# Division after two copies, a one-column exponential behind each Gelu, gate weights loaded in quarters, and the state-space output's transposes between the key and value projections

**Profile.** One profiled execution on the slowest core, in us unless ns is written; L12 is line 12 of the kernel. 1 busy time (PEld: TensorE's weight loads), 2 busy tenths in 40 slices (PEclk: granted clock), 3 DMA queues, 4 the chain that ended last, 5 costly groups with the idle time before them and its releaser, 6 DMA issues.

```text
span 2038.0 us, 36073 instructions; the slowest of 8 cores (2025.0 to 2038.0 us)
## 1 busy us (share of the span) xinstructions
PE 1920.1 (94%) x11310; PEld 996.5 (49%) x11310; DVE 914.5 (45%) x1962; ACT 828.4 (41%) x1694; POOL 390.6 (19%) x710
## 2 busy tenths in 40 slices
PE   4898888999999998889999999999999999999998
PEld 2565666444445666644444444444444444444443
DVE  4966678544554357754454232322323232322322
ACT  4765567434456656742242132323223132323211
POOL 4867665000003346510000200000000000000000
PEclk8998999999999999999999999999999999999999
DMA  7456557944354777682336982131302121121201
GB/s 187 117 149 161 151 183 187 175 141 140 112 127 101 160 131 190 162 184 93 109 119 110 204 162 73 39 106 32 114 11 83 52 83 63 49 96 32 93 1 63
DMA packets 154583, 231.59 MB, mean 114 GB/s; under 512 B 85792, under 2 KB 109984, under 8 KB 150560
## 3 DMA queue, kind: packets, MB, share of 16 engines
q1 hardware_dynamic: 144256, 182.62, 30.1%
q0 software_dynamic: 10144, 46.67, 13.7%
HBM read 202.27 MB, written 56.85 MB: 127 GB/s over the span
## 4 chain that ended last, share of the span: by engine, by line
PE 77%; DVE 6%; DMA 5%; issue 5%; ACT 5%; POOL 1%; SPq 1%; DVEq 0%; ACTq 0%; POOLq 0%
PE bank L1797 15%; PE bank L1804 15%; PE bank L1834 14%; PE bank L1419 9%; PE bank L873 4%; PE bank L1558 4%; PE bank L673 3%; PE bank L886 2%; PE bank L1536 2%; PE bank L1529 2%; DMA tab<-ssm_tab 2%; DMA xst<-x 1%; PE bank L1522 1%; DVE bank L1153 1%; PE bank L898 1%
## 5 line engine op out<-in xcount | busy, mean ns | idle before, releaser
L1797 PE MATMUL bank<-h2fm,wgu 128*128 128x512 bf16 x1408 | 332.6, 379 | 0.0
L1804 PE MATMUL bank<-h2fm,wgu 128*128 128x512 bf16 x1408 | 332.6, 379 | 0.0
L1775 DVE TENSOR_TENSOR actb<-silu,bank 128x512 bf16<-128x512 f32 x176 | 121.1, 688 | 425.0 <-PE bank L1804 412.2
L1834 PE MATMUL bank<-wd,actb 128*128 128x512 bf16 x1342 | 290.9, 379 | 0.5 <-DVE xr L1755 0.5
L1739 ACT ACTIVATE silu<-bank 128x512 f32<-128x512 f32 x176 | 105.1, 597 | 407.2 <-PE bank L1797 406.9
L1419 PE MATMUL bank<-h_fm,dpw 128*128 128x512 bf16 x1024 | 235.8, 383 | 6.0 <-ACT sA L1572 5.2
L1804 PEld LDWEIGHTS bank<-h2fm,wgu 128*128 128x128 bf16 x1408 | 137.8, 98 | 166.1
L1797 PEld LDWEIGHTS bank<-h2fm,wgu 128*128 128x128 bf16 x1408 | 137.7, 98 | 166.2
L1834 PEld LDWEIGHTS bank<-wd,actb 128*128 128x128 bf16 x1342 | 131.3, 98 | 159.0 <-issue 1.0
L873 PE MATMUL bank<-wg,h_fm 128*128 128x512 bf16 x768 | 189.8, 392 | 3.8 <-DMA wg<-wqkv 2.1
L1058 ACT ACTIVATE prob<-bank,ob 128x256 bf16<-128x256 f32 (+1 forms) x384 | 136.4, 427 | 95.3 <-DVE ob L1153 80.9
(11 more groups left out here) (192 smaller groups left out, 2579.7 us busy)
## 6 DMA issues: line engine op xcount, KB each, us to landing
xst<-x SPq DMA_DIRECT2D x32, 512.0 KB, 6.6
xres<-x SPq DMA_DIRECT2D x32, 512.0 KB, 5.2
x1buf<-xres SPq DMA_DIRECT2D x32, 512.0 KB, 3.9
xf<-x1buf SPq DMA_DIRECT2D x32, 512.0 KB, 4.6
xr<-x1buf SPq DMA_DIRECT2D x32, 512.0 KB, 3.6
out<-xr SPq DMA_DIRECT2D x32, 512.0 KB, 2.8
dpw<-wdp POOLq DMA_DIRECT2D x8, 1664.0 KB, 15.6
maty<-ssm_mats SPq DMA_DIRECT2D x16, 768.0 KB, 6.4
```

What stands on the lines that cost most here:

```text
L1775: e.tensor_tensor(out=AC3[:, c, :], in0=silu[m % 2][:], in1=banks[2 + m % 2][:, :], op=ALU.mult).then_inc(sg["f_act"], 1)
L1797: ins = e.matmul(banks[m % 2][:, :], lhsT=W[:, kc, cs], rhs=H2[:, kc, :], start=kc == 0, stop=kc == 7)
L1804: ins = e.matmul(banks[2 + m % 2][:, :], lhsT=W[:, 8 + kc, cs], rhs=H2[:, kc, :], start=kc == 0, stop=kc == 7)
L1834: ins = e.matmul(bF[k % 3][:, :], lhsT=AC3[:, c, i * 128:(i + 1) * 128], rhs=WDF[c][:, half * 512:(half + 1) * 512], start=c == 0, stop=c ...
```

**Old kernel.**

- time, three runs: 2036.19, 2036.32, 2144.55 us (median 2036.32)
- profiled execution: 2039.49 us, its span 2038.0 us
- spans of the eight cores: 2025.0 to 2038.0 us
- busy share of the span: PE 94%, DVE 45%, ACT 41%, POOL 19%
- PE busy in 750 to 800, 800 to 850, 850 to 900 us: 44.13, 41.70, 41.43 us of 50
- DVE busy in the same: 38.05, 37.19, 30.07 us

**Reference program.**

```python
h = rmsnorm(x, norm_mix_g)
proj = h @ w_in                      # q,k,v (12 heads of 64), u (512), two gates (2 x 1024)
for window, dilation in ((128, 1), (512, 4), (2048, 16)):      # 4 heads each
    o_g, lse_g = dilated_group_attention(q, k, v, window, dilation)
attn = sum(softmax(lse over groups) * o)                       # 256 wide
y = gelu(s5(u)) ; z = y @ w_glu ; ssm_out = za * sigmoid(zb)   # y: 512 wide
merged = gate0 * (attn @ w_attn_out) + gate1 * ssm_out
x = x + merged @ w_out
x = x + (silu(h2 @ w_ffn_gate) * (h2 @ w_ffn_up)) @ w_ffn_down
out = rmsnorm(x, norm_final_g)
```

**Modification.** VectorE copies the transposed keys and the transposed probabilities ahead of the division instead of behind it. ScalarE runs one Exp of one column after each pair of Gelus. In the four blocks with YT, TensorE makes the transposes after the key and query projection, not ahead of the probability transposes, and ScalarE's copy of them moves likewise. Each load of gate weights is cut into four; for the first two of each sequence the quarters start at blocks 31, 33, 35, 37 and 38, 40, 42, 44, where whole loads started at 36 and 40.

```diff
--- before.py
+++ after.py
@@ -106,6 +106,7 @@
             return [sb(top, f"{name}{i}", [128, 1], F32) for i in range(2)]
 
         ss, rs = small("ss"), small("rs")
+        warm = sb(top, "warm", [128, 16], F32)
         fss, frs, oss, ors = small("fss"), small("frs"), small("oss"), small("ors")
 
         Z0 = -(-nc.sbuf_base // 1024) * 1024
@@ -756,6 +757,7 @@
                     g0 = o * 4 + 2 * i
                     e.activation(out=Y5[:, :, g0:g0 + 2, :].rearrange("p s g c -> p g s c"),
                                  in_=bC[i][:, :].rearrange("p (g s c) -> p g s c", g=2, s=L), func=AF.Gelu).then_inc(sg["c_gelu"], 1)
+                e.activation(out=warm[:, q * 8 + o:q * 8 + o + 1], in_=rs[0][:, 0:1], func=AF.Exp, scale=0.0)
             if t in YT_AT[q]:
                 ch = YT_AT[q][t]
                 e.wait_ge(sg["c_ytr"], q * 8 + ch * 2 + 2)
@@ -992,11 +994,16 @@
                     pe_a(e, ix + 4)
                 if q == 0 and ix in TURN_AT:
                     pe_mats_turn(e, TURN_AT[ix])
-                pe_c(e, q, 2 * ix)
+                if 2 * ix not in YT_AT[q]:
+                    pe_c(e, q, 2 * ix)
                 if ix >= 1 and not by_dma(q, ix - 1):
                     pt(ix - 1)
                 if ix + 3 < NBLK:
-                    proj(ix + 3)
+                    proj_qk(ix + 3)
+                if 2 * ix in YT_AT[q]:
+                    pe_c(e, q, 2 * ix)
+                if ix + 3 < NBLK:
+                    proj_v(ix + 3)
                 if q == 0 and ix == 0:
                     pe_a(e, 4)
                 if q == 0 and ix in K_AT:
@@ -1102,14 +1109,16 @@
                     weight(ix)
                 if q == 0 and ix in TURN_AT:
                     act_mats_turn(e, TURN_AT[ix])
-                if 2 * ix in YT_AT[q]:
-                    act_c(e, q, 2 * ix)
                 if ix - 6 >= G2 and (ix - 6 - G2) % 4 == 0:
                     attn_copy((ix - 6 - G2) // 4)
                 if 2 * ix not in YT_AT[q]:
                     act_c(e, q, 2 * ix)
                 if ix + 3 < NBLK:
-                    evac(ix + 3)
+                    evac_qk(ix + 3)
+                if 2 * ix in YT_AT[q]:
+                    act_c(e, q, 2 * ix)
+                if ix + 3 < NBLK:
+                    evac_v(ix + 3)
                 if q == 1 and ix < 2:
                     act_a(e, LATE + 2 + ix)
                 if q == 0:
@@ -1209,12 +1218,12 @@
                 if ix - 2 >= G1:
                     fold(ix - 2)
                 maxima(ix)
-                if ix - 2 >= G2:
-                    divide(ix - 2)
                 if ix + 1 < NBLK:
                     qkcopy(ix + 1)
                 if ix >= 1 and not by_dma(q, ix - 1):
                     ptcopy(ix - 1)
+                if ix - 2 >= G2:
+                    divide(ix - 2)
                 dve_c(e, q, 2 * ix)
                 if q == 1 and ix < 3:
                     dve_a(e, LATE + ix + 1)
@@ -1334,11 +1343,12 @@
                     e.wait_ge(sg["s_e"], 8)
                     no_state()
                     e.wait_ge(sg["s_q"], 8)
-                if ix == 36:
-                    load_dp(e, 0)
-                if ix == 40:
-                    e.wait_ge(sg["b_proj"], N0 + 32)
-                    load_dp(e, 1)
+                if ix in DP0_AT:
+                    load_dp_part(e, 0, DP0_AT.index(ix))
+                if ix in DP1_AT:
+                    if ix == DP1_AT[0]:
+                        e.wait_ge(sg["b_proj"], N0 + 32)
+                    load_dp_part(e, 1, DP1_AT.index(ix))
                 if q == 1 and ix == 43:
                     e.wait_ge(sg["c_y"], 16 * (q + 1))
                     load_dp(e, 2)
@@ -1423,7 +1433,7 @@
 
             dc, g = ((0, 0), (0, 1), (1, 0), (1, 1), (2, 0))[k]
             if g == 0 and dc != 1:
-                e.wait_ge(sg[f"dp{dc // 2}_in"], 16 * (q + 1))
+                e.wait_ge(sg[f"dp{dc // 2}_in"], 64 * (q + 1))
             if k == 0:
                 e.wait_ge(sg["b_qk"], (q + 1) * NBLK)
             if k == 1:
@@ -1451,8 +1461,15 @@
             e.wait_ge(sg["b_attn"], 8 * (q + 1))
             e.dma_start(out=wos[:], in_=wout).then_inc(sg["wos_in"], 16)
 
+        DP0_AT, DP1_AT = (31, 33, 35, 37), (38, 40, 42, 44)
+
+        def load_dp_part(e, dp, part):
+            cs = slice(1664 * part, 1664 * (part + 1))
+            e.dma_start(out=dpw[dp][:, cs], in_=wdp[dp][:, cs]).then_inc(sg[f"dp{dp}_in"], 16)
+
         def load_dp(e, dp):
-            e.dma_start(out=dpw[dp][:], in_=wdp[dp]).then_inc(sg[f"dp{dp}_in"], 16)
+            for part in range(4):
+                load_dp_part(e, dp, part)
 
         def sp_d(e, q):
             front = sp_a if q == 0 else sp_f
```

**Outcome.** New time over old: 1.005, so close to no change.

The changed kernel takes 2046.8 us (median of 5 runs) against 2036.32 us, ratio 1.005 with a 95% interval of 1.0038 to 1.0061. The prediction was 2023 us.

What follows compares the result with a forecast made beforehand. TensorE was taken to bound the kernel. Division 9 us, transposes 3, exponential 2 and quartered loads under 1 were summed to 14 us less, 2022 us; the forecast was 2023 us, between 2012 and 2035.

Steps and rivals of the forecast that it cites:

- Quartered loads: Gate-weight loads on GpSimd's queue: quarters leave gaps for the small table loads, gaining under 1 us at little GpSimd cost.
- The moved transposes: Output transposes in attention: key and query projection covers their 3.1 + 4.0 us Gelu wait; half, 3 us, reaches the end.
- counter-case of 2040 us: Output transposes wait for copies behind the division, over 1 us in six blocks; earlier weight quarters delay state loads: 2040 us.
- The division behind the copies: Late attention, VectorE: division leaves the transposed-key wait; 4 to 5 light blocks of about 1 us per sequence gain 9 us.
- The one-column exponential: ScalarE, late attention: 1.28 us table load moves into idle time; some 2 us of both sequences' 10 lie on the path.

**Why the prediction was wrong.**

The cause of the slowdown is the order of the weight loads in GpSimd's queue. In the second sequence the third and fourth gate weights are issued in block 43, now as eight quarters, and the last quarter of the second weights in block 44, behind them. The fifth gate needs it and waits 9.6 us (core 0; 7.4 to 10.1 us on the eight cores), and TensorE's clock is low for some microseconds after: 10.0 us at the lower level in that stretch, where the kernel before has none (mean of the cores). With that quarter issued in block 43 ahead of the eight and nothing else changed, the kernel took 2033.69 us, ratio to before 0.9991 (0.9981 to 1.0001), where the change has 1.005. With the quartered loads alone in the kernel before, it was 1.0068. Point by point:

- **Quartered loads, "worth under 1 us" and of little cost to GpSimd: this step failed.** Only the transfers' size and GpSimd's load were weighed, not what the new issue points stand behind. Compare all loads quartered with all loads whole, the changes of order being in both. "Late blocks" here is the time from a sequence's first GS matmul to its first gate matmul, "first gates" that from there to its first GLU matmul, mean of the cores. Quartered, the first sequence's late blocks are 0.9 us shorter (less than the cores differ among themselves) and its first gates 0.6 us longer, the second's late blocks 4.5 us longer and its first gates 9.3 us. So quarters cost 13.4 us net. Of these, 9.9 us are the misplaced quarter (the second sequence's first gates take 25.6 us with it and 15.8 without) and 2.2 us come with the third and fourth weights in eight pieces: GpSimd issues them for 4.3 us while ScalarE and then TensorE wait for its small subtraction, and with two whole loads in their place the second sequence's late blocks fell from 111.5 to 109.0 us. The last 1.4 us go with the first two weights.
- **The moved transposes, forecast as 3 us of gain: wrong in sign.** The wait for the Gelu is covered, as was said, but the matmuls that overwrite the transposes' banks then wait 7.0 to 7.5 us per sequence for ScalarE's copy, which stands behind a table load, the Exps of its block and two other copies. With the transposes put back and all loads whole, the late blocks are 3.9 and 2.5 us shorter and the first sequence's first gates 1.4 us longer: a cost of 5.1 us. The prediction looked at VectorE's copy and expected these blocks to gain nothing; the copy that ends last is ScalarE's. The prediction's counter-case of 2040 us had these matmuls wait for copies behind VectorE's division, and the earlier quarters delay state loads. It had the overwriting right; the engine whose copy comes last and the way the loads collide were others.
- **The division behind the copies, forecast as 9 us: right in size, only in part for the reason given.** Alone it took 4.5 us from the first sequence's late blocks, 4.6 us from the second's and 1.0 us from its gates, and added 0.6 us to the first's gates, 9.5 us in sum; the kernel with it alone has a ratio of 0.9964 (0.9947 to 0.998), some 7 us. The wait for the transposed keys fell as was said, from 6.3 and 10.5 us to 1.8 and 3.3 us (core 6). But the prediction took the multiply as 0.76 us in every block, and its move as no gain in the heavy blocks, those with VectorE's state-space multiplies and scans. It took 0.42 us in light blocks and 1.30 to 1.39 us in heavy ones, where GpSimd's state-space product `P` ran beside it, and in its new place 0.42 to 0.72 us. So VectorE gained in the blocks that were counted as nothing: over the first sequence's 16 divisions its multiplies took 12.2 us before and 7.6 us with the division moved (core 6). TensorE also ran less at its lower clock, 0.9 and 1.7 us in the late blocks where it had been 3.8 and 7.3 us. How the 9.5 us divide among these wasn't separated; that the sum met the forecast is partly luck.
- **The one-column exponential, forecast as 2 us: 0.9 us at most.** ScalarE's idle time before its table loads went from 5.3 us per 8 loads to 0.1 us, but what the loads no longer wait the Exps wait in their place: in the second sequence's late blocks loads and Exps together stood 18.3 us for VectorE's maxima with the division's move alone and 16.0 us with the exponentials too (core 6). The load itself is 1283 ns in every row, and the Exp started at 837.23, 1.29 us after the load's start at 835.94. (The Trainium skill, "ScalarE: Activation LUTs", section "What ACT_TABLE_LOAD costs", states 1283 ns and adds a drain of about 1.38 us for each switch. The 1283 ns agree; no such drain is seen in the 1.29 us, and the measurement decides.)

From the kernel before, each step adds one part: the division -9.5 us, the exponentials -0.9, the transposes +5.1, the quarters +13.4. As they form one chain, their sum is by construction the +8.1 us by which the two kernels differ in late blocks and first gates together; it confirms none of them. The medians of the slowest core differ by 10.5 us.

**What to carry to other kernels.**

When a load is cut into pieces and spread over a loop, list the whole issue order of its queue anew, in every pass of the outer loop: a piece moved one block back may have passed behind a bulk load that was harmless before. Issuing costs the issuing engine as well, about 0.54 us for each piece here, so don't put eight pieces in front of a small operation that another engine waits for. And when work is moved to hide its wait, follow its output through each engine that copies it: the engine with the fuller program order, not the one with the longer copy, sets when the banks come free. Last, read single instructions beside a mean: one of 760 ns was made of 0.42 and 1.3 us, and the slow ones told where the gain lay.

**What the runs showed of the hardware.**

The issue of a load on GpSimd took about the same time for a quarter (416 KB, 4.30 us for 8) as for a whole (1664 KB, 1.06 us for 2): 0.53 to 0.60 us each in all rows.

The division's multiply on VectorE, the same instruction on the same shape, took 0.42 to 0.43 us or far longer, by what GpSimd did. In the late blocks of the kernel before, on the two cores looked at (0 and 6), all 21 multiplies that began while GpSimd's product `P` (about 2.5 us) ran took 1.30 to 1.39 us and ended 0.27 to 0.29 us after it; all others took 0.42 to 0.43 us. Behind the copies the multiply begins nearer the end of `P`, and the mean fell from 760 to 501 ns. That the one instruction holds up the other is read from these times; no run takes `P` away.

TensorE's granted clock was at its lower level for 10.0 us in the stretch of the 9.6 us wait and not at all there in the kernels without it. Single gate matmuls took up to 631 ns behind that wait, against a median of 379 ns (core 0, 830 to 930 us).
